# Output projection and routing over tiles of consecutive tokens, with the router stationary and the sample tile spread over 128 partitions

### Which function is being tuned?

```python
mixed = concat([rms_norm(y_ssm), rms_norm(y_att)]) @ w_out      # (tokens, 1024) @ (1024, 1024)
x = layer_norm(ALPHA * x + g1 * mixed)                          # g1, sc2, sh2: per request
h = x * (1 + sc2) + sh2
aff = sigmoid(h @ w_router)                                     # (tokens, 64)
_, eidx = top_k(aff + b_router, 6)                              # six experts for each token
routed = gated sum of SwiGLU expert outputs of h
ffn = routed + (silu(h @ w_s1) * (h @ w_s3)) @ w_s2             # the shared expert
y = layer_norm(ALPHA * x + g2 * ffn)
```

### What does the change do?

A prompt tile becomes 128 consecutive tokens, in `out_phase`, in `route_phase` (the shared expert) and in the last store. The router weights become the stationary operand and up to 512 tokens move past them, in three chunks (tiles 0 to 3, 4 to 7, the sample tile); the two halves of the depth go to the two lanes, and a small matmul per tile with `pair` (two identities) adds the lanes and gives tokens by experts. The sample tile is put on 128 partitions: partitions 0 to 63 hold columns 0 to 511 of its 64 tokens and partitions 64 to 127 the other columns, so its vectors are loaded again in that layout (`_s`), its sums come from a matmul with `pair` (`mean_ps`, `var_ps`), and its matmuls use two lanes. The core of the diff:

```diff
 def cols_of(i):
-    return slice(i, SEQ, LC) if i < TILES else slice(SEQ, TOK)
+    return slice(i * P, (i + 1) * P) if i < TILES else slice(SEQ, TOK)
 ...
 # TensorE, projection of the sample tile
+                    for k in range(KD):
+                        for n in range(2):
+                            mm = pe.matmul(psum[n * NS:(n + 1) * NS, 0, :], mixT[:, k, cols_of(i)],
+                                           wo[:, k, n * 512:(n + 1) * 512], start=(k == 0), stop=(k == KD - 1))
 ...
-            def affinity(i):
-                pe.wait_ge(hT_act, 2 * i + 2)
-                if i >= 2:
-                    pe.wait_ge(aff_made, i - 1)
-                for k in range(KD):
-                    mm = pe.matmul(psum[0:r, 6 + i % 2, 0:EXPERTS], mixT[:, k, cols_of(i)], wr[:, k],
-                                   start=(k == 0), stop=(k == KD - 1))
+            def affinity(g):
+                first, end = CHUNKS[g]          # CHUNKS = ((0, 4), (4, 8), (8, 9))
+                pe.wait_ge(hT_act, 2 * end if end <= TILES else 2 * TILES + 1)
+                for k in range(KD // 2):
+                    for l in range(2):
+                        mm = pe.matmul(psum[l * EXPERTS:(l + 1) * EXPERTS, 6, 0:n], wr[:, l * (KD // 2) + k],
+                                       mixT[:, l * (KD // 2) + k, at], start=(k == 0), stop=(k == KD // 2 - 1))
+            def token_rows(g):                  # ScalarE has copied psum bank 6 to affT
+                pe.wait_ge(affT_made, g + 1)
+                for i in range(first, end):
+                        mm = pe.matmul(psum[:, 7, i * EXPERTS:(i + 1) * EXPERTS], affT[:, c:c + P], pair[:, 0],
+                                       start=True, stop=True)
 ...
-            for i in range(NTL):
-                if i + 1 < NTL:
-                    mixed(i + 1)
-                if i >= 1:
-                    affinity(i - 1)
-                (transposes of tile i)
-            affinity(NTL - 1)
+            for i in range(TILES):
+                mixed(i + 1)
+                if i == 4:
+                    affinity(0)
+                if i == 6:
+                    token_rows(0)
+                turn(i)
+            pe.wait_ge(x_made, NTL)
+            pe.matmul(psum[:, 1, 0:1], both, st[:, TILES, 0:1], start=True, stop=True).then_inc(mean_ps, 1)
+            affinity(1)
+            pe.wait_ge(sq_made, 2 * NTL)
+            pe.matmul(psum[:, 1, 1:2], both, st[:, TILES, 2:3], start=True, stop=True).then_inc(var_ps, 1)
+            token_rows(1)
+            turn(TILES)
+            affinity(2)
+            token_rows(2)
 ...
 # route_phase, shared expert of the sample tile: two lanes of 256 columns
+                    for l in range(2):
+                        own = w13[:, k].rearrange("p (j f l) -> p l j f", j=2, l=2)[:, l]
+                        mm = pe.matmul(psum[l * NS:(l + 1) * NS, i % 2, 0:FE].rearrange("p (j f) -> p j f", j=2),
+                                       mixT[:, k, tile_cols(i)], own, start=(k == 0), stop=(k == KD - 1))
```

More of the change, by code:

```diff
@@ L2079, in out_buffers @@
     w = {"wo": room.take(KD, D), "wr": room.take(KD, EXPERTS), "lg": room.take(D), "lb": room.take(D)}
-    w |= {n: room.take(2, D) for n in ("g1", "sc2", "sh2")}
+    w |= {n: room.take(D) for n in ("g1", "sc2", "sh2")}
+    w |= {n + "_s": room.take(HALF) for n in ("g1", "sc2", "sh2", "lg", "lb")}
     w |= {n: new_sem(nc, n) for n in ("wo_land", "mod_land")}
     return w
+HALF = D // 2
+OUT_LOADS = 3 + 3 * 2 + 2 + 2 * 2 + 1
 def load_out(sp, a, scr, w):
@@ L2089, in load_out @@
                      ).then_inc(w["wo_land"], 16)
[L2090 to L2094, removed]
+    for dst, part in (("g1", G1), ("sc2", SC2), ("sh2", SH2)):
+        load_rows(sp, w[dst], scr["mod"], part, 0, w["mod_land"])
+        for c in range(2):
+            at = part + c * HALF
+            sp.dma_start(w[dst + "_s"][c * NS:(c + 1) * NS],
+                         scr["mod"][1:, at:at + HALF].unsqueeze(1).broadcast_to([NB, NT, HALF])
+                         ).then_inc(w["mod_land"], 16)
+    for dst, name in (("lg", "ln1_g"), ("lb", "ln1_b")):
+        sp.dma_start(w[dst], a[name][0].partition_broadcast(P)).then_inc(w["mod_land"], 16)
+        for c in range(2):
+            sp.dma_start(w[dst + "_s"][c * NS:(c + 1) * NS],
+                         a[name][0, c * HALF:(c + 1) * HALF].partition_broadcast(NS)).then_inc(w["mod_land"], 16)
     sp.dma_start(w["wr"], a["w_router"][0].rearrange("(p k) e -> p k e", k=KD)).then_inc(w["mod_land"], 16)
@@ L2277, in sem @@
             return new_sem(nc, name)
-        wo, wr, g1, sc2, sh2, lg, lb, wo_land, mod_land = (w[n] for n in (
-            "wo", "wr", "g1", "sc2", "sh2", "lg", "lb", "wo_land", "mod_land"))
+        wo, wr, wo_land, mod_land = (w[n] for n in ("wo", "wr", "wo_land", "mod_land"))
+        g1, sc2, sh2, lg, lb = ((w[n], w[n + "_s"]) for n in ("g1", "sc2", "sh2", "lg", "lb"))
         xt = sb("xt2", [P, 2, D])
@@ L2286, in out_phase @@
         zero = sb("zero", [P, D])
+        pair = sb("pair", [P, 2, NS])
+        affT = sb("affT", [P, 512])
         st = sb("st", [P, NTL, 4])
@@ L2292, in out_phase @@
         st_clear = sem("st_clear")
-        hT_ps, hT_act, aff_ps, aff_made = (sem(n) for n in ("hT_ps", "hT_act", "aff_ps", "aff_made"))
+        hT_ps, hT_act, affT_ps, affT_made, aff_ps, aff_made = (sem(n) for n in (
+            "hT_ps", "hT_act", "affT_ps", "affT_made", "aff_ps", "aff_made"))
+        pair_made, mean_ps, var_ps = sem("pair_made"), sem("mean_ps"), sem("var_ps")
         x1_out = [sem(f"x1_out{i}") for i in range(2)]
@@ L2298, in out_phase, with wide, part, halves @@
         block = ctx.enter_context(nc.Block())
-        def rows_of(i):
-            return P if i < TILES else NS
-        def cols_of(i):
-            return slice(i, SEQ, LC) if i < TILES else slice(SEQ, TOK)
[L2306 to L2309, removed]
+        CHUNKS = ((0, 4), (4, 8), (8, 9))
+        def wide(i):
+            return D if i < TILES else HALF
+        def part(i, buf):
+            return buf[:, i % 2, 0:wide(i)]
+        def cols_of(i):
+            return slice(i * P, (i + 1) * P) if i < TILES else slice(SEQ, TOK)
+        def halves(i, buf, dram):
+            if i < TILES:
+                return [(part(i, buf), dram[i * P:(i + 1) * P])]
+            return [(part(i, buf)[c * NS:(c + 1) * NS], dram[SEQ:TOK, c * HALF:(c + 1) * HALF]) for c in range(2)]
+        def scores(dve, g):
+            first, end = CHUNKS[g]
+            dve.wait_ge(aff_ps, g + 1)
+            if g < 2:
+                nc.vector.tensor_copy(aff[:, first:end].rearrange("p t e -> p (t e)"),
+                                      psum[:, 7, first * EXPERTS:end * EXPERTS]).then_inc(aff_made, 1)
+            else:
+                nc.vector.tensor_copy(aff[0:NS, TILES], psum[0:NS, 6, EXPERTS:2 * EXPERTS]).then_inc(aff_made, 1)
         @block.sync
@@ L2313, in store @@
             def store(i):
-                r = rows_of(i)
                 sp.wait_ge(x1_made, 2 * i + 2)
-                sp.dma_start(scr["x1"][i * P:i * P + r], x1[0:r, i % 2]).then_inc(x1_out[i % 2], 16)
+                for src, dst in halves(i, x1, scr["x1"]):
+                    sp.dma_start(dst, src).then_inc(x1_out[i % 2], 16)
                 sp.wait_ge(h2_made, i + 1)
-                sp.dma_start(scr["h2"][i * P:i * P + r], h2[0:r, i % 2]).then_inc(h2_out[i % 2], 16)
+                for src, dst in halves(i, h2, scr["h2"]):
+                    sp.dma_start(dst, src).then_inc(h2_out[i % 2], 16)
             for i in range(NTL):
-                r = rows_of(i)
                 if i >= 2:
                     sp.wait_ge(x_made, i - 1)
-                src = a["x_prompt"][0].rearrange("(c s) d -> s c d", s=LC)[i] if i < TILES else \
-                    a["x_sample"].rearrange("b t d -> (b t) d")
-                sp.dma_start(xt[0:r, i % 2], src).then_inc(x_land[i % 2], 16)
+                if i < TILES:
+                    sp.dma_start(xt[:, i % 2], a["x_prompt"][0, i * P:(i + 1) * P]).then_inc(x_land[i % 2], 16)
+                else:
+                    rows = a["x_sample"].rearrange("b t d -> (b t) d")
+                    for c in range(2):
+                        sp.dma_start(part(i, xt)[c * NS:(c + 1) * NS], rows[:, c * HALF:(c + 1) * HALF]
+                                     ).then_inc(x_land[i % 2], 16)
                 if i >= 2:
@@ L2353, in _, with turned @@
                     pool.wait_ge(x1_out[i % 2], 16 * (i // 2))
-                nc.gpsimd.tensor_tensor(x1[0:r, i % 2], xr[0:r, i % 2], lg[0:r], ALU.mult).then_inc(x1_made, 1)
+                nc.gpsimd.tensor_tensor(part(i, x1), part(i, xr), lg[s], ALU.mult).then_inc(x1_made, 1)
                 pool.wait_ge(x1_made, 2 * i + 1)
-                nc.gpsimd.tensor_tensor(x1[0:r, i % 2], x1[0:r, i % 2], lb[0:r], ALU.add).then_inc(x1_made, 1)
+                nc.gpsimd.tensor_tensor(part(i, x1), part(i, x1), lb[s], ALU.add).then_inc(x1_made, 1)
```

(150 more changed lines are left out.)

64 lines of the change are left out of this document (31 added, 33 removed).

### What does the profiler show before the change?

The page is one execution under the profiler, slowest core; times in us unless marked ns, Lnnn a source line. Parts: engine busy times, 40 slices in busy tenths (PEclk is TensorE's granted clock), DMA queues, the critical chain, the costliest instruction groups (busy, mean ns, idle before and its releaser), DMA issues. The chain is left out here.

```text
span 2332.2 us, 29652 instructions
## 1 busy us (share of the span) xinstructions
PE 1976.0 (85%) x9088; PEld 1071.4 (46%) x9089; DVE 881.4 (38%) x1931; ACT 596.5 (26%) x1190; POOL 445.6 (19%) x799
## 2 busy tenths in 40 slices
PE   5799969863488769779998989999999999999965
PEld 1466656521176545436765643433333343333322
DVE  6210056599778553246446631111111111111107
ACT  2200013147487722142111101111111111111115
POOL 0220000134211110002331012222222222222210
PEclk8799988975597689889998999999999999999987
DMA  9700020101000055341252368969789878998667
GB/s 358 291 0 1 0 59 3 23 21 37 1 1 1 1 218 218 146 163 66 88 184 82 118 263 295 323 210 319 219 312 358 274 254 304 315 342 315 229 195 287
DMA packets 91296, 401.88 MB, mean 172 GB/s; under 512 B 25385, under 2 KB 32297, under 8 KB 61898
## 3 DMA queue, kind: packets, MB, share of 16 engines
q1 hardware_dynamic: 66274, 304.86, 34.6%
q0 software_dynamic: 23392, 91.27, 13.9%
q10 hardware_dynamic: 1552, 4.75, 0.5%
HBM read 355.41 MB, written 63.95 MB: 180 GB/s over the span
## 5 line engine op out<-in xcount | busy, mean ns | idle before, releaser
L3147 PE MATMUL psum<-wx,hT_x 128*64 128x512 f32 x2208 | 496.9, 602 | 40.4 <-DMA wx<-in_w_e 27.9
L3147 PEld LDWEIGHTS psum<-wx,hT_x 128*64 128x64 f32 x2208 | 184.1, 138 | 352.1 <-issue 352.1
L3073 DVE COPY hT_x<-psum 128x512 f32<-128x512 f32 x69 | 47.7, 691 | 552.8 <-PE psum L3134 552.8
L3187 PE MATMUL psum<-wx,hidT_x 128*64 128x512 f32 x1104 | 252.1, 598 | 1.3 <-ACT hidT_x L3090 1.3
L3090 ACT COPY hidT_x<-psum 128x256 f32<-128x256 f32 x69 | 25.7, 372 | 496.3 <-PE psum L3171 496.3
L2431 PE MATMUL psum<-wx 128*128 128x512 f32 (+1 forms) x288 | 131.0, 615 | 1.4 <-PEq L2103 1.4
L3187 PEld LDWEIGHTS psum<-wx,hidT_x 128*64 128x64 f32 x1104 | 73.1, 136 | 128.0 <-issue 118.2
L3124 DVE TENSOR_SCALAR y_x<-psum,slot_gate 128x512 f32<-128x512 f32 x69 | 51.8, 751 | 194.8 <-PE psum L3187 186.4
L3062 POOL DMA_INDIRECT scr_acc<-y_x,add_idx x69 | 110.9, 1607 | 38.8 <-issue 38.8
L2431 PEld LDWEIGHTS psum<-wx 128*128 128x128 f32 (+1 forms) x288 | 84.5, 296 | 43.5 <-issue 16.7
L3097 ACT ACTIVATE y_x<-psum,slot_gate 128x512 f32<-128x512 f32 x69 | 47.4, 687 | 222.3 <-PE psum L3187 212.7
(11 more groups left out here) (699 smaller groups left out, 3226.6 us busy)
## 6 DMA issues: line engine op xcount, KB each, us to landing
wx<-in_w_e SPq DMA_DIRECT2D x201, 1024.0 KB, 9.9
wa<-in_w_ada SPq DMA_DIRECT2D x8, 3072.0 KB, 12.5
xt<-in_x_prompt SPq DMA_DIRECT2D x16, 512.0 KB, 4.9
f<-scr_acc SPq DMA_DIRECT2D x16, 512.0 KB, 12.6
scr_acc<-zero SPq DMA_DIRECT2D x11, 512.0 KB, 13.7
wx<-in_w_out SPq DMA_DIRECT2D x2, 2048.0 KB, 12.2
scr_x<-x SPq DMA_DIRECT2D x8, 512.0 KB, 2.7
scr_h<-h SPq DMA_DIRECT2D x8, 512.0 KB, 3.6
```

Of the source, the lines that this page charges most:

```text
L3073: copy(hT[:, par, 4 * half:4 * half + 4], psum[:, half, :].rearrange("p (k c) -> p k c", k=4)).then_inc(done, 1)
L3147: mm = pe.matmul(psum[at, 2 + par, :].rearrange("p (j f) -> p j f", j=2), hT[:, par, k, at], w13[:, :, k], start=(k == 0), stop=(k == KD - 1))
L3187: mm = pe.matmul(psum[at, 5 + c, :], hidT[:, k, at], w2[:, k, c * 512:(c + 1) * 512], start=(k == 0), stop=(k == 1))
```

### How long did it take before?

| what | before |
|---|---|
| time, median of 3 runs (lowest to highest) | 2335.89 us (2335.3 to 2337.7) |
| span of the profiled execution | 2332.2 us |
| TensorE matmul busy | 1976.0 us (85%) |
| TensorE weight load busy (overlaps the matmuls) | 1071.4 us (46%) |
| VectorE, ScalarE, GpSimd busy | 881.4, 596.5, 445.6 us |
| first matmul of `out_phase` (source view of its projection) | at 1063.6 us |
| 1060 to 1120 us: TensorE, VectorE busy; granted clock | 58.58, 35.00 us of 60; 0.97 |
| 1120 to 1180 us: the same | 60.00, 26.24 us of 60; 0.94 |
| 1180 to 1235 us: the same | 53.62, 21.82 us of 55; 0.88 |
| 1235 to 1260 us: the same | 17.47, 16.10 us of 25; 0.72 |
| 1260 to 1320 us (`route_phase`): the same | 57.59, 48.80 us of 60; 1.00 |

### What happened to the run time?

Run time went down by 1.3%.

The changed kernel took 2304.61 us (median; 2302.25 to 2306.62), against 2335.60 us for the kernel before on the same chip: a ratio of 0.9872, with a 95% interval from 0.9858 to 0.9886, so 31 us less.

What follows compares the result with a forecast made beforehand. The prediction took TensorE to set the pace of the output stage. Savings of 17 us before the last prompt projection ends, 13 us in the tail and 3 us in the shared expert sum to 33 us: 2303 us, between 2293 and 2315.

Steps and rivals of the forecast that it cites:

- consecutive tokens alone give little. The router is what counts.: Output stage: strided weight loads hide behind the projection's 32 instructions, so token order gives little; the router's new form matters.
- Loop: 17 us forecast: Output stage before the last prompt projection ends: six 3.8 us score passes go, one chunk comes in, saving 17 us.
- four row matmuls: Output stage: the small matmuls belonging to the new score chunk, put at about 2 us beside the chunk's 3.6 us.
- Tail: 13 us forecast: Last prompt projection's end to last score copy: 37.7 us falls to 24 to 25 us, 13 us less.
- The shorter tail could uncover the zero stores: End of output stage: zero stores and shared weight loads issued there could be uncovered, giving back a few microseconds.
- Shared expert: 3 us forecast: Shared expert: its sample tile in two lanes gives perhaps 3 us more, where TensorE binds.
- The way to a slower kernel: Expert stage: new row order or lower clock stretches 496.9 us of up matmuls by 10%, costing 50 us; slower: chance 0.03.

### Why was the prediction right, and where it was not?

The time was right: 2304.6 us against a forecast of 2303. The main cause is as forecast too: TensorE was never idle in the output stage's loop over the prompt tiles (busy 124.7 of 124.7 us before, 105.1 of 105.1 after), and the router's score passes left it. A score pass is the 16 instructions that held one tile's tokens stationary and moved 64 router columns past them. "Loop" runs from the read of the first tile's projection to that of the last prompt tile's, "tail" from there to the routing stage. The loop went from 124.7 to 105.2 us, 19.5 of the 31 us; the tail gave 8.2 us (41.4 to 33.2) and the routing stage 3.9 us (133.6 to 129.7). The forecast was 17, 13 and 3 us. That the total came so close is in part luck: a loop forecast too low and a tail forecast too high nearly cancel.

**The step that failed: "consecutive tokens alone give little. The router is what counts."** With the token order changed alone the kernel took 2314.5 us, 20 us less; with the router changed alone, 2311.9 us, 23 us less; with both, 2308.2 us, 26 us less. Each removes most of the same cost, so neither can be called the cause alone. The forecast looked at the projection, whose strided weight loads do hide (14.02 us with strided loads, 13.90 us with plain ones, at full clock). It took the score pass's 3.79 us as a given length. But in that pass, with 64 moving columns to an instruction, the weight loads do not hide: they were busy for 3.80 us of a stretch of 4.00, and with the token order changed alone their mean length fell from 333 to 192 ns and the pass from 3.79 to 1.89 us. Then the clock: after four of the first six of these passes the granted clock was 0.57 to 0.62 for a while, and the transposes and the start of the projection behind them were slow, 1.3 to 1.6 us a tile; with the short pass it was 1.00 throughout. The forecast had neither; its sum needed only the pass's whole length, which the new router takes away.

The Trainium skill, "SBUF — State Buffer", section "Door 1: The DMA port swizzle", says that SBUF is read in lines of 16 bytes and that each access that goes on to a new line pays. Tokens 8 fp32 apart are on a new line each time, and the traces agree: 315 against 192 ns for the projection's loads, and 7.54 against 3.65 us for the score chunk when the same tokens move instead. No run here tries a smaller step, so that the line is the reason is not shown.

**Loop: 17 us forecast, 19.5 us measured.** The forecast took six passes out of the loop; the trace has five there, 19.0 us, and the sixth stands behind the last prompt projection, in the tail. One chunk of 3.65 us came in (forecast 3.6), and its four row matmuls (forecast 2 us) took 1.0 us, in the tail. What the forecast did not have is the slow clock after three of the five passes, 4.3 us together: with no pass in front a tile took 14.7 us, with one 18.4 us twice and 19.7 to 20.0 us three times.

**Tail: 13 us forecast, 10.1 us to the last score copy (37.7 to 27.6), 8.2 us to the next stage (41.4 to 33.2).** First the sum itself: of its 37.7 us the forecast takes 7.8 us for the sample projection, 3.8 us for one more score pass and 3 us for the layer norm, and adds 1 to 2 us of waiting and 3.6 us for the second chunk. That makes 27.7 to 28.7 us, not the 24 to 25 us that it put down. The 27.6 us measured agree with the corrected sum, but not term by term. Up to the read of the sample tile's projection the tail lost 10.1 us (20.1 to 10.0): the projection fell to 7.09 us, the sixth pass, which the forecast had counted in the loop, and the slow clock behind it went, and the wait for the last prompt tile's layer norm was 1.34 us, as forecast. From that read to the last score copy it lost nothing (17.6 us before, 17.7 after), where the pass and the layer norm should have given 6.8 us and the chunk cost 3.6. Two things took more, 2.9 us together. The residual of the sample tile took 2.13 us instead of about 0.7 for half the columns (1.22 us is a whole tile's): it started at 1194.73 us while GpSimd worked on the tile before until 1196.32 us. And the second score chunk, which stands in front of the variance sum, took 5.08 us instead of 3.65, with a granted clock of 0.51 from 1197.4 to 1200.5 us, after TensorE had waited twice (1.34 and 1.71 us).

The forecast also had the wrong end of the tail. It followed the chain to the last score copy, but the last tile's stores to memory end the stage: in all the kernels measured but the changed one, the one before included, the next stage began 5.4 to 5.5 us after the first of these stores went out, while its distance from the last score copy varied from 1.6 to 3.9 us; in the changed kernel, whose stores stood behind the zeros, it was 9.5 us. These stores wait for GpSimd's two products over the sample tile.

The Trainium skill, "SBUF — State Buffer", section "Who interferes with whom", says that a VectorE instruction with two SBUF inputs contends with a GpSimd instruction that reads SBUF, and that the later of the two waits for the whole of the other. This case agrees: the last VectorE operation of a prompt tile, which starts while GpSimd's first product runs, takes 3.25 us; the one before it, of the same shape, starts 0.05 us ahead of GpSimd and takes 1.23 us.

**"The shorter tail could uncover the zero stores": it did.** These are 14 DMA stores of zeros, issued in one block at the end of the output stage. With them issued earlier the changed kernel took 2298.2 us and its tail 29.2 instead of 33.2 us; in the kernel before the same move changed nothing (2334.6 us). These 4 us are what the sample tile's new layout gains there, 3.2 us of them through GpSimd's half as long products: with token order and router changed and the old layout the tail is 33.2 us with late zeros and 33.3 us with early ones. So in the output stage the layout brought nothing yet, and the tail's 8.2 us are those of token order and router: in the kernel with these two alone, where the passes and the slow clock were gone and ScalarE's copies in front of the sample tile's layer norm half as long, its projection was read 4.4 us earlier, and the layer norm's squares began 3.8 us sooner after that.

**Shared expert: 3 us forecast, 4 us measured**, and it all comes from the sample tile: 133.6 us of routing before, 133.7 with token order and router changed, 129.7 with the two lanes; its first matmul fell from 7.08 to 3.84 us.

**The way to a slower kernel did not come about.** The experts' up matmuls took 495.9 us (496.9 before), and the time from the first of them to the end 953.6 us (953.0).

### What carries over to other kernels?

Before the length of a matmul with few moving columns is put down to its shape, compare it with its weight loads: here a step in the stationary slice, not the matmul, set half of the score pass (3.79 us with it, 1.89 without), and a reordering of the tokens alone was worth two thirds of the change (20 of 31 us). Where two parts of a change attack the same cost, run each alone; their gains don't add. And when a stage is made shorter, look for what really ends it and for what was hidden under its end: here the last small stores ended it, bulk stores in front of them that had cost nothing before took back 4 us, and spreading these over the loop regained it.

### What did the runs show of the hardware that was not expected?

A step of 8 fp32 elements doubled the time with a moving operand, as it did in the score pass with a stationary one: 16 two-lane instructions of 512 columns took 7.54 us, against 3.65 us without the step, at the same full clock. ScalarE's writes paid for it too: in the loop its copies of the transposes took 1.12 us each into tokens 8 apart (kernel before) and 0.59 us into consecutive ones.

TensorE can count as busy for the whole of a stretch and still lose clock: the stretch of a score pass with strided loads was busy for 4.00 of 4.00 us at clock 1.00, and the granted clock of the stretch after it was 0.57. It did not happen after every such pass, and what decides it stays open.
